# Idle transposes ahead of two steps of scores, and new step orders on TensorE, VectorE and ScalarE

## The edit

A new kind of step, "keep_busy", is written into the list twice. On TensorE it waits for a PSUM bank to be free and transposes the identity into it a few times; nothing reads the result, and the other engines skip the step. It stands five times the transpose ahead of scores 15 (causal heads, bank P 0) and ten times ahead of scores 17 (selected heads, an O bank). The lists `MOVES` then place the first one between turn_weights 27 and attend 25; the second stays between scores 16 and scores 17.

```diff
+        def keep_busy(n, bank, freed):
+            st = add("keep_busy")
+            st.n, st.bank, st.freed = n, bank, freed
...
         mix(c[8]); mix(c[9]); turn_weights(c[8]); turn_weights(c[9])
+        keep_busy(5, Pb[0], free["P", 0])
         c += [causal_item(5, 0), causal_item(5, 1)]
...
         turn_weights(d[0]); turn_weights(d[1])
+        keep_busy(10, Ob[count.o % 2], free["O", count.o % 2])
         d += [idx_item(2, 0), idx_item(3, 0)]
...
+                elif st.kind == "keep_busy":
+                    wait(st.freed)
+                    for _ in range(st.n):
+                        pe.transpose(st.bank[:, 0:P], ident[:], ident[:])
```

## Baseline

| what | value |
|---|---|
| median of 3 runs | 916.82 us (916.73 to 917.13) |
| the profiled execution | 917.02 us |
| its span | 915.3 us, 13465 instructions |
| mean granted TensorE clock | 0.996 |
| busy: TensorE, VectorE, ScalarE, GpSimd | 98%, 66%, 53%, 7% of the span |

### One profiled run, no edit

How to read it: one execution, slowest core, us unless ns; L and a number is a source line. 1 busy time by engine, 2 the same in 40 slices (tenths; PEclk the granted TensorE clock), 3 DMA queues, 4 the chain that set the end, 5 groups by cost and what they waited for, 6 DMA issues and landing times.

```text
span 915.3 us, 13465 instructions
## 1 busy us (share of the span) xinstructions
PE 900.7 (98%) x4796; PEld 753.7 (82%) x4796; DVE 607.9 (66%) x927; ACT 488.7 (53%) x755; POOL 60.3 (7%) x124
## 2 busy tenths in 40 slices
PE   9999999999999999999999999999999999999998
PEld 8777778888888887768888888887886888888887
DVE  5769866655555678865855555657997666555565
ACT  6585756444444566673644444456475564444452
POOL 1203110000000110000200000014110010000000
PEclk9999999999999999999999999999998999999999
DMA  8936054755555542427755556536351447555541
GB/s 294 338 139 196 36 182 156 237 198 192 183 183 189 179 171 63 149 93 284 251 202 191 183 184 191 159 119 224 127 176 47 138 139 230 183 183 190 189 171 47
DMA packets 96884, 159.88 MB, mean 175 GB/s; under 512 B 5968, under 2 KB 37920, under 8 KB 96840
## 3 DMA queue, kind: packets, MB, share of 16 engines
q1 hardware_dynamic: 94240, 155.08, 50.8%
q10 hardware_dynamic: 2568, 4.21, 1.4%
q0 software_dynamic: 32, 0.02, 0.0%
HBM read 158.21 MB, written 3.16 MB: 176 GB/s over the span
## 4 chain that ended last, share of the span: by engine, by line
PE 87%; DVE 5%; ACT 3%; POOL 2%; issue 2%; DMA 1%; SPq 0%; POOLq 0%; DVEq 0%; ACTq 0%
PE turn L1744 10%; PE proj L1744 9%; PE score L1688 6%; PE score L1689 5%; PE score L1690 5%; PE outp L1688 5%; PE outp L1690 5%; PE outp L1689 5%; PE turn L1748 5%; PE proj L1688 5%; PE proj L1690 5%; PE proj L1748 5%; PE proj L1689 5%; PE turn L1734 1%; PE score L1886 1%
## 5 line engine op out<-in xcount | busy, mean ns | idle before, releaser
L2013 DVE TENSOR_TENSOR wlo<-raw,whi 128x2048 fp32r<-128x2048 f32 (+1 forms) x131 | 297.1, 2277 | 178.0 <-ACT whi L1439 132.7
L1439 ACT ACTIVATE whi<-raw 128x2048 fp32r<-128x2048 f32 x64 | 122.7, 1917 | 162.5 <-PE turn L1748 76.2
L1428 ACT ACTIVATE whi<-raw 128x2048 fp32r<-128x2048 f32 (+1 forms) x67 | 125.8, 1898 | 56.0 <-PE score L1690 16.2
L1688 PE MATMUL proj<-whi,set 128*128 128x512 f32 (+2 forms) x266 | 104.8, 394 | 0.2 <-issue 0.2
L1690 PE MATMUL proj<-whi,set 128*128 128x512 f32 (+2 forms) x266 | 102.2, 384 | 0.0
L1689 PE MATMUL proj<-wlo,set 128*128 128x512 f32 (+2 forms) x266 | 101.9, 383 | 0.0
L1744 PE MATMUL turn<-set,whi 128*128 128x512 f32 x384 | 96.3, 393 | 0.0
L1744 PE MATMUL proj<-set,whi 128*128 128x512 f32 x384 | 95.6, 391 | 0.0
L1688 PE MATMUL score<-whi,set 128*128 128x512 f32 x232 | 91.4, 394 | 0.0
L1689 PE MATMUL score<-wlo,set 128*128 128x512 f32 x232 | 90.6, 390 | 0.0
L1690 PE MATMUL score<-whi,set 128*128 128x512 f32 x232 | 90.4, 390 | 0.0
(11 more groups left out here) (248 smaller groups left out, 1276.3 us busy)
## 6 DMA issues: line engine op xcount, KB each, us to landing
raw<-in_a_w_up SPq DMA_DIRECT2D x32, 512.0 KB, 4.4
raw<-in_a_w_down SPq DMA_DIRECT2D x32, 512.0 KB, 4.6
raw<-in_b_w_up SPq DMA_DIRECT2D x32, 512.0 KB, 4.4
raw<-in_b_w_down SPq DMA_DIRECT2D x32, 512.0 KB, 4.6
raw<-in_w_gate SPq DMA_DIRECT2D x22, 512.0 KB, 4.0
raw<-in_w_up SPq DMA_DIRECT2D x22, 512.0 KB, 5.0
raw<-in_w_down SPq DMA_DIRECT2D x22, 512.0 KB, 4.1
raw<-in_a_w_in SPq DMA_DIRECT2D x20, 512.0 KB, 6.7
```

The lines of the kernel that those rows point to most:

```text
L1428: return act.activation(shaped(whi, u)[:, ks, :], shaped(raw, u)[:, ks, :], ACT.Copy)
L1439: act.activation(shaped(whi, u), shaped(raw, u), ACT.Copy).then_inc(hi_done, 1)
L1688: pe.matmul(out_, hi, wh, start=start, stop=False)
L2013: return dve.tensor_tensor(shaped(wlo, u)[:, ks, :], shaped(raw, u)[:, ks, :], shaped(whi, u)[:, ks, :], ALU.subtract)
```

## Measured

Change in run time: -0.62%.

Six executions of the changed kernel have a median of 911.16 us (910.89 to 913.29); the kernel before, in as many executions beside it, 917.38 (916.73 to 917.91). The ratio is 0.9938, with a 95% interval of 0.9925 to 0.9951: faster, by about 6 us, where 3.4 were forecast.

A forecast was written before the change was run, and what follows sets the result against it. TensorE, busy 900.7 of 915.3 us, was taken to bound the kernel, so only its idle stretches and clock count. −0.8 −1.3 −0.9 −0.4 = −3.4 us took the median from 916.82 to 913.4, own range 911.2 to 914.9.

The forecast's parts named there:

- first stage: Attention stage before the first long loop: attend 4's wait −0.7, a short rope wait −0.2; −0.9 us, bounds −2 and +0.5.
- causal stage: Attention stage between the long loops: exps 26 can start when scores 13 ends; −0.4 us, bounds −1.4 and +0.6.
- up to scores 17: Selected stage: with split 53 moved back, the query's chain brings scores 17 sooner; −1.3 us, bounds −2.6 and +0.9.
- clock, up to multiply 72: Selected stage behind scores 17: at full clock turn_weights 34 starts about 0.8 us sooner; −0.8, bounds 0 and −2.
- Carried to scores 14: Causal stage: the 0.4 us by which exps 26 starts sooner reaches scores 14 and goes along the dependent steps.
- some 2 us: Selected stage: how much sooner query_norm could begin on VectorE, near 669.3, with split 53 behind retention_scores 3.
- 0.50 still granted behind the transposes: Sign of being wrong: half clock remains after the ten idle transposes ahead of scores 17.
- the clock falls anyway: Rival, selected stage: the clock drops despite the ten transposes, 914.2 us; chance 0.17.
- what it does in the three attention stages: Premise: the change's whole worth arises at 0 to 141, 309 to 427 and 595 to 727 us.
- The orders give nothing: Rival, whole kernel: one chain loses what another gains and only the clock comes back, 916.0 us; chance 0.15.
- The index chain is late: Rival, selected stage: index_sum 1 comes later than 644.08 us and delays scores 17; 5 us later gives 918.9; chance 0.12.
- The whole gap goes: Rival, selected stage: the whole gap ahead of scores 17 vanishes, −1.3 more and the clock's upper bound, near 911; chance 0.06.

The follow-up runs named there:

- ten_only: The changed kernel with the five idle transposes of the causal stage issued zero times, the ten ahead of scores 17 kept: 912.14 us, ratio 0.9942.
- tail_only: The kernel before with only the orders behind the last heads' attend 39 and turn_operand 30 new, on VectorE and ScalarE: 916.99 us, ratio 0.9990.
- orders_only: The changed kernel with both groups of idle transposes issued zero times, the new orders kept: 912.62 us, ratio 0.9945.
- split_53_back: The changed kernel with split 53 on ScalarE again ahead of the query's evacuation and retention_out 1: 916.05 us, ratio 0.9977.
- gain_behind_maxima: The changed kernel with two VectorE steps moved: select 14 ahead of exps 32, group_gain 0 behind exps 33: 911.64 us, ratio 0.9933.

## Looking back

### Why the prediction was right in sign and too small

The sum was −3.4 us; the profiled execution of ten_only against that of before gives −5.9 (spans of 909.4 and 915.3), by the columns of the table. The medians give −6.2, of which 0.6 is the kernel before, whose median over six executions is 917.38 and not the 916.82 that the forecast started from. That 911.16 still lies near the forecast's own range (911.2 to 914.9) and inside the outer one is luck as much as judgement: two stages were mis-sized in opposite directions, and one was left out.

```
term                      predicted   measured
first stage                  -0.9       -2.20
causal stage                 -0.4        0.00
up to scores 17              -1.3       -1.77
clock, up to multiply 72     -0.8       -1.15
multiply 72 to third loop     none      +0.17
last block                    none      -0.95
```

*First stage: mis-sized by 1.3 us.* The step that failed is the sum of attend 4's wait (−0.7) and a short one on the rope (−0.2), with "Waits of later steps I leave as they are". Nearly half of the gain was never in the list of waits. TensorE's timeline behind attend 4, before and then after:

```profile
90.12 1.43 PE L1896 MATMUL turn<-ident,e 128*128 128x128 f32 x8
91.55 1.40 PE L1871 MATMUL turn<-ident,zq 128*128 128x128 f32 x8
```

```profile
88.21 0.60 PE L1906 MATMUL turn<-ident,e 128*128 128x128 f32 x4
88.74 1.15 PE L1931 MATMUL outp<-wT,memkv 128*64 128x128 f32 x16
...
91.43 1.09 PE L1881 MATMUL turn<-ident,zq 128*128 128x128 f32 x8
```

Eight transposes of weights took 1.43 us and eight of heads 1.40 before; after, four of the first took 0.60 and eight of the second 1.09. So stalls stood inside the rows, shown as busy: of the 2.3 us that the first stage lost, 1.03 are busy time (137.14 against 136.11 us) and 1.27 idle. The two stretched rows, against 1.09 us each, account for 0.65 of the 1.03; where the rest stood is not shown. The bound of −2, "all idle there", was passed for this reason.

*Causal stage: nothing.* The maximum still comes 0.6 us late (0.7 in the earlier trace rows). VectorE's rows of exps 26 and of exps 27 behind it, in ten_only:

```profile
390.06 0.29 DVE L2251 CUSTOM_DVE_ANT_0 e<-score,cmask 128x128 f32<-128x128 f32 x1 [1.14 <-PE score L1896]
...
390.72 0.42 DVE L2251 CUSTOM_DVE_ANT_0 e<-score,cmask 128x256 f32<-128x256 f32 x1
```

The first step of the working came true: exps 26 now starts when scores 13 ends, VectorE having waited for it. "Carried to scores 14" failed: exps 27 starts 0.66 us later, where 0.42 passed before (392.49 to 392.91), and so two thirds of the gain are gone again. Probably it waits until turn_weights 25 (TensorE, 389.92 to 390.58) has read the weights that it overwrites; no run tests that. The five transposes cost nothing, as said, and for the reason given: they stand in the wait of attend 26.

*Up to scores 17: right mechanism, 0.5 us too small.* The query's first sum moves from 244.8 to 242.6 us after the second loop's start, 2.2 sooner, where "some 2 us" was said. The squares, which I had let give back up to half of it, passed on 1.8: the group's sums start 1.76 sooner and scores 17 1.77. Filling the wait at turn_heads 20 did what was said, it moved scores 16. The gap ahead of scores 17 is 2.4 us in ten_only and 3.4 in the profiled execution, 1.3 of it filled; 2.7 had been said.

*The clock: right in four executions of six, and there 0.35 us too small.* "Right" was to show as a clock row without a low slice, and it does, but that sign is too coarse: the profiled execution has one and was at half clock for some 3.3 us all the same, which meets the sign of being wrong, "0.50 still granted behind the transposes". The rival "the clock falls anyway" is true of 2 executions in 6. Its price is that of the column of multiply 72: 7.30 us where the clock held, 7.85 in the profiled execution, 8.45 before.

*The last block: missed.* The premise that failed is that the change is worth "what it does in the three attention stages". I took no stage behind 727 us into the sum, although the list of waits shows 1.6 us there, the only wait of that stage, and although steps ahead of it move on ScalarE and VectorE. tail_only shows that they make most of the difference.

*The other signs.* Ten transposes between scores 16 and scores 17 (131 ns each, 120 said), no wait at turn_heads 20 or attend 4 and no new wait above 1 us are there. The loops start 2.3 us sooner, where 0.9 and 1.3 were said. The wait for the maximum, said to fall below 1.8 us, is 1.06 in ten_only and 2.07 in the profiled execution, where GpSimd was first.

*The rivals.* "The orders give nothing" is refuted by orders_only. "The index chain is late" is too: its second sum is made at 638.99 us, 5.1 sooner than in the earlier trace rows and 2.8 when the earlier stages' gain is taken off. "The whole gap goes" gave the right time, near 911, for another reason: the gap is still there.

What stays open: what decides between VectorE and GpSimd from one execution to the next (the starts are 0.00 to 0.55 us apart; GpSimd's is put down to the landing of the gain in some profiles, to VectorE in others), and why one of five executions with twenty transposes still lost the clock.

### What to carry to other kernels

Read the list of waits to the end of the span, and compare stretched rows of one kind (eight transposes in 1.43 us here and 1.09 there) as well as listed waits: nearly half of a stage's gain can stand inside busy rows. A step's own wait counts when you move it ahead of others on its engine: split 53, 1.9 us long, cost 4.4 us at its old place in the new order. Before you compare two profiles, find the stretches in which executions of one kernel differ (here one product of 0.69 or 1.77 us, and the clock), and compare executions in which they agree.

### What had not been expected of the hardware

Two equal operations of 128x512 on VectorE and GpSimd: in all profiles but that of split_53_back (and of gain_behind_maxima, where they don't start together) whichever starts first takes 0.7 (VectorE) or 1.3 us (GpSimd), the other 1.69 to 1.83; a difference of 0.05 us in their starts decides 1 us of the kernel, from execution to execution. And the clock: with TensorE doing 1.3 us of idle transposes ahead of scores 17, in a gap of 1.4 to 3.7 us by the profiles, its mean was 1.000 in 16 of 27 executions, and in 2 of 5 with plain products; without, in a gap of 2.4 to 3.6 us, it was 0.996 or 0.998 in each of 93, and 0.50 was granted behind the gap in the profiles (from 689 to 695 us in that of before). With ten transposes and 2.8 us of waiting behind them (split_53_back) the mean was below 1.000 in all 10.
